# RWKV-7 scan of a two-block float32 kernel: the chunk inverses grown in pairs, in the four quadrants of TensorE

## The edit

Chunks 2 and 1, then 4 and 3, go through their levels in lockstep. The even chunk stays in the diagonal quadrants; the odd one is put into the two others (`side`), and its products alternate with the even chunk's one by one. For that the odd chunk's transposed inverse lies in the opposite halves of the partitions, so after each level but the first and the last ScalarE makes two more copies, of 64 partitions each, out of PSUM with the halves crossed (`tm_crossed`), and VectorE transposes from there. Chunk 0 now goes through its levels alone, ahead of chunk 1. The order of the work of all three engines is new.

```diff
+        def side(c, q):
+            return (q + c) % 2
...
-                for n, (q, p) in enumerate(heads):
-                    r, cols_of = (HALF if c else EARLY)[q % 2], (at if c else early)(q, p)
-                    last = mm(ps[r, 2 * (c % 2), cols_of], tmt[c][r, cols_of],
-                              const("ident64")[r, 0:CH if c else CH // 2], n < 2, n >= 14)
...
+            def flip_both(c, d):
+                for x in (c, d):
+                    pe.wait_ge(first_inverse, x + 1)
+                    if x >= 2:
+                        pe.wait_ge(t_turned[x % 2], past(x, 0))
+                for n, (q, p) in enumerate(heads):
+                    last_c = turned_first(c, n, q, p)
+                    last_d = turned_first(d, n, q, p)
+                last_c.then_inc(u_ready[c % 2], 1)
+                last_d.then_inc(u_ready[d % 2], 1)
...
+                r = HALF[q % 2]
+                return mm(ps[HALF[side(c, q)], bank, at(q, p)], gram[c][r, q, p, 0:CH], tm[c % 2][r, at(q, p)])
...
+            def y_both(c, d, m):
+                for x in (c, d):
+                    pe.wait_ge(t_kept[x % 2], past(x, 0) + LEVELS.index(m) + 1)
+                for q, p in heads:
+                    last_c = y_of(c, m, q, p)
+                    last_d = y_of(d, m, q, p)
...
+                r = HALF[side(c, q)]
+                return add_on(ps[HALF[q % 2], bank, at(q, p)], tmt[c][r, at(q, p)], ysb[c % 2][r, at(q, p)])
...
+            def u_both(c, d, m):
+                u_wanted(c, m)
+                u_wanted(d, m)
+                for q, p in heads:
+                    last_c = u_of(c, m, q, p)
+                    last_d = u_of(d, m, q, p)
...
@@ TensorE, from value(7) on @@
+            grow_u(0, 2)
+            grams(2)
+            grow_y(0, 4)
...
+            grow_u(0, 4)
+            grow_y(0, 8)
+            grams(3)
+            grow_u(0, 8)
+            flip_both(2, 1)
+            y_both(2, 1, 2)
+            grams(4)
+            u_both(2, 1, 2)
+            y_both(2, 1, 4)
+            u_both(2, 1, 4)
             turn(0)
+            y_both(2, 1, 8)
             keys(0)
+            u_both(2, 1, 8)
             solve(0)
+            y_both(2, 1, 16)
             gain(0)
             answer(0)
+            u_both(2, 1, 16)
             turn(1)
+            y_both(2, 1, 32)
             keys(1)
+            u_both(2, 1, 32)
             recall(1)
+            flip_both(4, 3)
             solve(1)
+            y_both(4, 3, 2)
...
             keys(3)
             recall(3)
+            y_both(4, 3, 32)
+            u_both(4, 3, 32)
             solve(3)
@@ ScalarE @@
+                if c % 2 and m > 1:
+                    if past(c, 0) + li > 1:
+                        act.wait_ge(t_turned[1], past(c, 0) + li - 1)
+                    for half in range(2):
+                        last = cp(tm_crossed[HALF[1 - half], :], ps[HALF[half], 2, :])
+                    last.then_inc(y_act.sem, 1)
...
+            def keep_both(c, d, m=1):
+                keep(c, m)
+                keep(d, m)
@@ VectorE @@
+                if m != levels_of(c)[-1] and c % 2:
+                    y_act.wait(dve, "t_crossed", c // 2 * 4 + li + 1)
+                    v.transpose(tmt[c], tm_crossed).then_inc(t_turned[1], 1)
...
+            def y_both(c, d, m):
+                grow_y(c, m)
+                grow_y(d, m)
+
+            def u_both(c, d, m):
+                grow_u(c, m)
+                grow_u(d, m)
```

More of the change, by code:

```diff
@@ L590, in program @@
         y_pe = Steps(sem("y_pe"), "centred_a:4 sum_a:1 spread_a:2 centred_b:1 sum_b:1 spread_b:1")
-        y_act = Steps(sem("y_act"), "squared_a:4 inv_a:1 squared_b:1 inv_b:1")
+        y_act = Steps(sem("y_act"), "t_crossed:8 squared_a:4 inv_a:1 squared_b:1 inv_b:1")
         y_dve = Steps(sem("y_dve"), "gated_a:4 gated_b:1")
@@ L612, in scaled_heads @@
             return arena[head_rows(n), at:at + P]
+        tm_crossed = arena[:, head_at + 2 * P:head_at + 2 * P + KT * CH]
+        assert head_at + 2 * P + KT * CH <= width
         heads_by_gain = arena[:, tmp_at + KT * P:tmp_at + KT * P + KT * 16].rearrange("p (n h) -> p n h", n=KT)
@@ L1034, in flip, with turned_first @@
                 for n, (q, p) in enumerate(heads):
-                    r, cols_of = (HALF if c else EARLY)[q % 2], (at if c else early)(q, p)
-                    last = mm(ps[r, 2 * (c % 2), cols_of], tmt[c][r, cols_of],
-                              const("ident64")[r, 0:CH if c else CH // 2], n < 2, n >= 14)
+                    last = turned_first(c, n, q, p)
                 last.then_inc(u_ready[c % 2], 1)
+            def turned_first(c, n, q, p):
+                rows, cols_of = HALF if c else EARLY, (at if c else early)(q, p)
+                r = rows[side(c, q)]
+                return mm(ps[rows[q % 2], 2 * (c % 2), cols_of], tmt[c][r, cols_of],
+                          const("ident64")[r, 0:CH if c else CH // 2], n < 2, n >= 14)
@@ new lines, in flip_both, with y_of @@
+            def flip_both(c, d):
[8 more added lines that the diff above has]
+                last_d.then_inc(u_ready[d % 2], 1)
+            def y_of(c, m, q, p):
+                bank = 2 * (c % 2) + 1
+                if c == 0:
+                    r = EARLY[q % 2]
+                    return mm(ps[r, bank, early(q, p)], gram[c][r, q, p, 0:CH // 2], tm[0][r, early(q, p)])
+                if m == CH // 2:
+                    r = EARLY[q % 2]
+                    return mm(ps[LATE[side(c, q)], bank, early(q, p)], gram[c][r, q, p, CH // 2:CH],
+                              tm[c % 2][r, early(q, p)])
+                r = HALF[q % 2]
+                return mm(ps[HALF[side(c, q)], bank, at(q, p)], gram[c][r, q, p, 0:CH], tm[c % 2][r, at(q, p)])
@@ L1040, in grow_y @@
             def grow_y(c, m):
-                li = LEVELS.index(m)
-                pe.wait_ge(t_kept[c % 2], past(c, 0) + li + 1)
+                pe.wait_ge(t_kept[c % 2], past(c, 0) + LEVELS.index(m) + 1)
                 for q, p in heads:
[L1044 to L1053, removed]
@@ L1054, in grow_y @@
-                last.then_inc(y_ready[c % 2], 1)
-            def grow_u(c, m):
+                    last = y_of(c, m, q, p)
+                last.then_inc(y_ready[c % 2], 1)
+            def y_both(c, d, m):
[4 more added lines that the diff above has]
+                    last_d = y_of(d, m, q, p)
+                last_c.then_inc(y_ready[c % 2], 1)
+                last_d.then_inc(y_ready[d % 2], 1)
@@ L1057, in grow_u, with u_wanted @@
+            def u_wanted(c, m):
                 li = LEVELS.index(m)
@@ L1060, in grow_u, with u_of @@
                     pe.wait_ge(t_turned[c % 2], past(c, 0) + li)
-                for q, p in heads:
[L1062 to L1071, removed]
-                last.then_inc(u_ready[c % 2], 1)
+            def u_of(c, m, q, p):
+                bank = 2 * (c % 2)
+                if m == CH // 2:
+                    r = LATE[side(c, q)]
+                    return mm(ps[EARLY[side(c, q)], bank, early(q, p)], ysb[c % 2][r, early(q, p)],
+                              tmt[c][r, late(q, p)])
+                if c == 0:
+                    r, cols_of = EARLY[q % 2], early(q, p)
+                    if m == levels_of(c)[-1]:
+                        return mm(ps[r, bank, cols_of], ysb[0][r, cols_of], tmt[c][r, cols_of])
+                    return add_on(ps[r, bank, cols_of], tmt[c][r, cols_of], ysb[0][r, cols_of])
+                r = HALF[side(c, q)]
+                return add_on(ps[HALF[q % 2], bank, at(q, p)], tmt[c][r, at(q, p)], ysb[c % 2][r, at(q, p)])
+            def grow_u(c, m):
+                u_wanted(c, m)
+                for q, p in heads:
+                    last = u_of(c, m, q, p)
+                last.then_inc(u_ready[c % 2], 1)
+            def u_both(c, d, m):
+                u_wanted(c, m)
+                u_wanted(d, m)
+                for q, p in heads:
+                    last_c = u_of(c, m, q, p)
+                    last_d = u_of(d, m, q, p)
+                last_c.then_inc(u_ready[c % 2], 1)
+                last_d.then_inc(u_ready[d % 2], 1)
             def turn(c):
@@ L1104, in keys @@
                     s_ = HALF[1 - q % 2]
-                    last = mm(ps[HALF[q % 2], 6 + p, rhs_at(q)], gram[c][s_, q, p, 0:CH], uv[c % 2][s_, q, p, :],
-                              q < 2, q >= KT - 2)
+                    last = mm(ps[HALF[side(c, q)], 6 + p, rhs_at(q)], gram[c][s_, q, p, 0:CH],
+                              uv[c % 2][s_, q, p, :], q < 2, q >= KT - 2)
                 last.then_inc(rhs_ready, 1)
@@ L1112, in recall @@
                 for q, p in heads:
-                    last = add_on(ps[HALF[q % 2], 6 + p, rhs_at(q)], ar[HALF[p], 0, q, toks(c)],
+                    last = add_on(ps[HALF[side(c, q)], 6 + p, rhs_at(q)], ar[HALF[p], 0, q, toks(c)],
                                   states[(c - 1) % 2][HALF[p], q, :])
@@ L1124, in solve @@
                 for q, p in heads:
```

(136 more changed lines are left out.)

## What the kernel has to compute

```python
def step(S, inp):                       # one token, all 16 heads of 64
    r_t, w_t, k_t, v_t, a_t, b_t = inp
    sa = jnp.einsum('bhij,bhj->bhi', S, a_t)
    S = (S * w_t[:, :, None, :] + sa[..., None] * b_t[:, :, None, :]
         + v_t[..., None] * k_t[:, :, None, :])
    return S, jnp.einsum('bhij,bhj->bhi', S, r_t)

S0 = jnp.zeros((bsz, N_HEADS, HEAD_DIM, HEAD_DIM), f32)
_, y = lax.scan(step, S0, seq)          # 272 tokens
```

## The kernel as it stood

| | before |
|---|---|
| median of 3 runs | 1364.5 us (1364.32 to 1364.69) |
| the profiled execution's own time | 1364.56 us |
| its span | 1362.8 us |
| TensorE (PE) busy | 1336.2 us, 98% |
| weight loads (PEld) busy | 1252.2 us, 92% |
| VectorE (DVE) busy | 938.1 us, 69% |
| ScalarE (ACT) busy | 350.6 us, 26% |
| TensorE in the chain that ended last | 86% |
| VectorE and ScalarE in that chain | 9% and 3% |
| granted clock, mean | 0.998 |

### Its profile

The page is one execution under the profiler, slowest core; times in us unless marked ns, Lnnn a source line. Parts: engine busy times, 40 slices in busy tenths (PEclk is TensorE's granted clock), DMA queues, the critical chain, the costliest instruction groups (busy, mean ns, idle before and its releaser), DMA issues.

```text
span 1362.8 us, 29589 instructions
## 1 busy us (share of the span) xinstructions
PE 1336.2 (98%) x12336; PEld 1252.2 (92%) x12336; DVE 938.1 (69%) x1904; ACT 350.6 (26%) x810; POOL 29.2 (2%) x34
## 2 busy tenths in 40 slices
PE   9999999999999999999998999999999999999997
PEld 8999888999999997888896999999999779999997
DVE  4798442337885456768754799996685557999965
ACT  1334202242000022242233233331111423343311
POOL 0140000000002000000000000000000000000000
PEclk9999999999999999999999999999999999999999
DMA  9444334146444441331000444445444113444442
GB/s 373 172 156 155 109 140 169 66 167 224 173 168 164 177 156 62 121 127 63 4 4 9 155 139 169 158 155 185 167 173 157 63 47 141 157 176 163 180 182 72
DMA packets 57134, 190.73 MB, mean 140 GB/s; under 512 B 9232, under 2 KB 11536, under 8 KB 56752
## 3 DMA queue, kind: packets, MB, share of 16 engines
q1 hardware_dynamic: 50768, 180.93, 36.8%
q10 hardware_dynamic: 6240, 7.97, 1.8%
HBM read 187.82 MB, written 1.05 MB: 139 GB/s over the span
## 4 chain that ended last, share of the span: by engine, by line
PE 86%; DVE 9%; ACT 3%; issue 2%; DMA 0%; DVEq 0%; ACTq 0%; PEldq 0%
PE ps L2124 68%; PE ps L912 16%; PE ps L1010 2%; DVE arena L1881 1%; DVE arena L963 1%; DVE arena L961 1%; DVE arena L966 1%; ACT arena L1488 0%; DMA arena<-in_x_t 0%; DVE arena L1869 0%; DVE arena L1684 0%; ACT arena L2482 0%; DVE arena L964 0%; DVE arena L972 0%; DVE arena L971 0%
## 5 line engine op out<-in xcount | busy, mean ns | idle before, releaser
L2124 PE MATMUL ps<-arena,ring 128*128 128x128 f32 (+6 forms) x3632 | 593.4, 313 | 3.9 <-DVE arena L2671 0.9
L2124 PEld LDWEIGHTS ps<-arena,ring 128*128 128x128 f32 x3632 | 520.9, 191 | 47.9 <-issue 5.8
L2124 PE MATMUL ps<-arena 128*128 128x128 f32 (+11 forms) x4910 | 470.6, 263 | 7.4 <-ACT arena L1488 2.4
L2124 PEld LDWEIGHTS ps<-arena 128*128 128x128 f32 (+4 forms) x4910 | 427.7, 170 | 26.6 <-issue 8.9
L961 DVE TENSOR_TENSOR arena<-ring 128x512 f32<-128x512 f32 x126 | 87.1, 691 | 95.5 <-PE ps L2124 95.1
L912 PE MATMUL ps<-arena 128*128 128x136 f32 (+1 forms) x1216 | 151.0, 277 | 0.0
L912 PEld LDWEIGHTS ps<-arena 128*128 128x128 f32 x1216 | 144.3, 190 | 0.1
L935 ACT COPY arena<-ps 128x128 f32<-128x128 f32 (+2 forms) x98 | 26.1, 267 | 401.2 <-PE ps L2124 340.2
L912 PE MATMUL ps<-arena,ring 128*128 128x136 f32 (+1 forms) x912 | 116.3, 277 | 1.0 <-DVE arena L974 1.0
L912 PEld LDWEIGHTS ps<-arena,ring 128*128 128x128 f32 x912 | 110.0, 190 | 1.8 <-DVE arena L974 1.4
L963 DVE TENSOR_TENSOR arena<-arena,ring 128x512 f32<-128x512 f32 x126 | 89.6, 711 | 4.3
(11 more groups left out here) (287 smaller groups left out, 958.8 us busy)
## 6 DMA issues: line engine op xcount, KB each, us to landing
ring<-in_stream SPq DMA_DIRECT2D x342, 512.0 KB, 3.8
consts<-in_consts ACTq DMA_DIRECT2D x1, 1420.0 KB, 13.2
arena<-in_mem_t ACTq DMA_DIRECT2D x1, 1024.0 KB, 9.0
res<-in_x_t ACTq DMA_DIRECT2D x1, 1024.0 KB, 19.1
out_t<-arena SPq DMA_DIRECT2D x4, 256.0 KB, 2.5
arena<-in_x_t ACTq DMA_DIRECT2D x3, 256.0 KB, 5.3
arena<-in_g ACTq DMA_DIRECT2D x1, 640.0 KB, 6.0
arena<-in_w ACTq DMA_DIRECT2D x2, 256.0 KB, 4.8
```

The source lines that it names most:

```text
L2124: return nc.tensor.matmul(out, lhs, rhs, start=start, stop=stop)
```

## A guess before measuring

The scan was taken as bound mostly by TensorE, then by the lockstep chain: 657 + 17.5 + 7 + 6 + 17.5 + 7 = 712, to 720 between levels, `gain(3)` at 722.5 against 723.8; 1363 us, range 1358 to 1368.

## Timing with the edit

The edit cost 0.73% of the run time.

| | before | after |
|---|---|---|
| median | 1364.58 us (1364.32 to 1364.69, 4 runs) | 1374.96 us (1372.96 to 1375.48, 4 runs) |
| ratio, 95% interval | | 1.0073 [1.0061, 1.0085] |
| span of the profiled execution | 1362.8 us | 1373.7 us |
| TensorE busy | 1336.2 us | 1333.1 us |
| ScalarE busy | 350.6 us | 358.9 us |

The account below looks back on a forecast made before the run.

Parts of the forecast that it names:

- A paired step takes 1.2 us in place of two of 1.0, and saves 16 us of products.: Scan, 18 paired steps: a pair of chunks needs about 1.2 us against 2.1, taking off about 16 us of TensorE time.
- Most of that does not shorten the path, since one level of two chunks becomes a chain of 5.8 us through the three engines.: Scan levels in lockstep: product 1.2, ScalarE copies 2.3, transpose 0.71, masks 1.37, handovers about 0.2, so 5.8 us a level.
- The first pair's level 2 ends near 657 us, and the state's last gain starts near 722.5.: Scan: first pair's level 2 ends near 657 us; `gain(3)` starts at about 722.5, against 723.8 before.
- The sum is 1 to 2 us saved.: Whole kernel: TensorE follows from `gain(3)` to the end, so 1 to 2 us saved; chance of faster 0.42.
- The strongest way to the other side: Scan chain: each inserted piece delays it by its full length, twice what was counted, 1369 us; chance of slower 0.24.

## Review

### Why the prediction was wrong

The forecast was 1363 us, in 1358 to 1368; 1374.96 was measured. The main cause of the outcome is TensorE's granted clock: lockstep makes TensorE wait, after the waits the clock falls from 2.4 to 1.2 GHz, and the work behind each wait takes up to twice as long. With the waits filled by products whose result is never read the changed kernel takes 1366.8 us, 8.2 us less, and the granted clock is 0.999 in its profiled execution, against 0.986. The two profiled spans differ by 10.1 us (the slowest of four executions against the fastest of ten).

- *A paired step takes 1.2 us in place of two of 1.0, and saves 16 us of products.* Right: 64 weight loads of 64x64 took 1.02 us, as long as 32 in two quadrants. With the waits filled TensorE was busy for 1331.2 us, about 12.3 of them filler, against 1336.2 before: about 17 us of products saved, an estimate from these rows.
- *Most of that does not shorten the path, since one level of two chunks becomes a chain of 5.8 us through the three engines.* Right. With the clock held, a level took 6.05 us (the starts of two second products, 656.53 and 662.58 us), of which the filler cost up to 0.4. VectorE's odd transposes waited 7.8 us in all for the crossed copies.
- *The first pair's level 2 ends near 657 us, and the state's last gain starts near 722.5.* With the clock held that second product ends at 657.7, and the gain starts at 724.65, 2.2 us later than forecast, in part perhaps for the filler; before the change it started at 723.80. As the kernel stands the gain starts at 730.90.
- *The sum is 1 to 2 us saved.* This is the step that failed. Every term was taken at the full clock that the rows of before showed, where TensorE waited little (9.1 us busy or more in seven of the nine stretches of 10 us from 640 to 730 us, 8.1 in the least), while the sum itself left TensorE 3.4 us of each level without a product of the ring (5.8 - 2 x 1.2), to be filled by the work between the levels or not at all. The term left out, the lower clock, measured 8.2 us by the medians and 10.1 by the profiled spans: about 6.5 in the first pair, where chunk 0 alone opens a wait of 2.7 us and three more low stretches follow, nothing from 687 to 724 us (the filler at the end then gives back a little, so that 6.3 are left at the start of `gain(3)`), and 3.8 from there on, where `gain`, `answer`, `centre_a` and `turn(4)` run at half the clock. With the clock held the changed kernel is still 0.8 us slower than the kernel before by the profiled spans and 2.0 us by the medians (ratio 1.0017). That is within the forecast's range, but not the 1 to 2 us faster that it summed to.
- *The strongest way to the other side was that each inserted piece delays the chain by its full length, 1369 us.* The time was lost on that side, and more of it, but not by that mechanism: with the clock held the kernel took 1366.8 us, filler included.

The Trainium skill, TensorE: Matmul & The Clock Gate, section HAM oscillation, tells of a kernel whose waits lower the clock for the work behind them, so that a wait costs more than its length. The waits there are for transfers, those here for ScalarE and VectorE. The runs here agree: `centre_a` took 3.14 us at the lower clock and 1.66 at the full one. It would have been the rival to put a number on.

What stays open: why the clock fell after some waits of 1 to 2 us and not after others of like length between 687 and 724 us, nor after waits of 1.54 and 1.28 us in the kernel before (with only the last waits filled it fell there too, from 686 to 692.5 us); and whether the remaining 0.8 to 2 us are the length of the ring, the filler itself, or the late instructions told of below.

### What to carry to other kernels

When a change makes an engine's work shorter and its waits longer, cost the work behind each new wait at TensorE's lower clock as well, as the bad case, for the clock does not fall behind every wait; a stagger of two independent chains that keeps TensorE busy is worth more than its busy time shows. Work whose result is never read, put into the waits, is a quick test of such a loss: here it gave back 8 of 10 us. It tells the least that the clock costs, since the filler can delay the work behind it. Lockstep for the sake of packing the array did not pay here even with the clock held (1366.8 us against 1364.8), since the ring's other engines, with two copies, two crossed copies, a transpose and two masks, are the longer part of a level.

### What the runs showed of the hardware that was not expected

The clock fell though no wait of TensorE in the scan of the changed kernel was longer than 2.72 us, and it did not always fall inside a wait. Three half microseconds of that kernel in which it fell (columns as in the stretches above):

```profile
644.00:644.50 0.50, 0.00 (x0) 0.00 (x0) 0.50 (x2) 0.00 (x0) 0.00 (x0) 0.93 0.00 0
668.00:668.50 0.50, 0.50 (x10) 0.50 (x12) 0.50 (x1) 0.49 (x2) 0.00 (x0) 0.82 0.12 33
726.00:726.50 0.50, 0.33 (x21) 0.22 (x13) 0.13 (x1) 0.00 (x0) 0.00 (x0) 0.85 0.17 33
```

The first is inside the wait of 2.72 us. In the second `turn(0)` was running without a wait; the wait of 2.07 us before it had ended at 666.8 us. In the third 64 products of 32x32 were just ending, behind a wait of only 1.04 us.

In the kernels in lockstep in four quadrants TensorE stopped for 0.5 to 1.2 us in the middle of a step, with no semaphore that the profile names. Three such rows, from the timelines of the changed kernel, of the one with all waits filled and of the one with the last ones filled:

```profile
709.50 1.87 PE L2151 MATMUL ps<-arena 64*64 64x64 f32 x78 [0.55 <-issue]
```

```profile
708.53 0.91 PE L1016 MATMUL ps<-arena 128*64 128x64 f32 x22 [0.93 <-issue]
```

```profile
724.79 0.31 PE L2157 MATMUL ps<-arena 32*32 32x32 f32 x12 [1.21 <-issue]
```

The kernel before shows none on its matmuls among its waits from 636 to 741 us. Nor does the kernel in lockstep with both chunks in the diagonal quadrants show one in the middle of a step; the staggered kernel with crossed copies shows one, of 0.21 us. In four quadrants an instruction of 64x64 starts every 16 ns (1.02 us for 64), in two every 32 ns, so instructions are used up twice as fast; whether their supply is what stops is not shown, and the second of the three rows is inside `answer(2)`, which no odd chunk shares.
